# Decay differences of a state-space scan formed on TensorE, one wide relu in place of three

## The edit

TensorE forms the differences of the sums itself: into bank 7, per head, one product with `SEL3` and one accumulating product in which the sums are the stationary operand and `NSEL3`, the negated `SEL3`, is the moving one. One relu of 384 columns without a bias reads that bank. `half_r` now waits for the exponential that reads its bank and not for the relus. Two transposes and two copies that made the bias columns go away.

```diff
--- before.py
+++ after.py
@@ -650,6 +650,7 @@
         X3 = c(SEQ // 2).bitcast(BF16)
         SELR = c(3 * 32)
         SEL3 = c(HEADS // 2).bitcast(BF16)
+        NSEL3 = c(HEADS // 2).bitcast(BF16)
 
         assert c.at <= 32768
         CHUNK = (slice(0, META), slice(META, META + P), slice(META + P, TM))
@@ -781,6 +782,8 @@
                                       ident[32 * r:32 * r + 32, 32 * r:32 * r + HEADS]).then_inc(s("sel"), 1)
             nc.vector.tensor_copy(SELR[0:HEADS, :].rearrange("p (r h) -> p r h", r=3),
                                   ident[0:HEADS, 0:32].unsqueeze(1).to_broadcast([HEADS, 3, 32])).then_inc(s("sel"), 1)
+            dve.wait_ge(s("sel"), 4)
+            nc.vector.tensor_scalar(NSEL3[0:96, :], SEL3[0:96, :], -1.0, None, ALU.mult).then_inc(s("sel"), 1)
             dve.wait_ge(slabs_done, 1 + RING)
             nc.vector.tensor_scalar(DTR[0:HEADS, :], bank[0][0:HEADS, 0:TM], V("dt_bias")[0:HEADS, :], None,
                                     ALU.add).then_inc(up_evac, 1)
@@ -847,10 +850,10 @@
             nc.vector.tensor_copy(TOK[0:META, 0:HEADS], bank[2][0:META, 0:HEADS]).then_inc(s("tok"), 1)
             nc.vector.tensor_copy(TOK[0:META, 3 * HEADS:4 * HEADS], bank[2][0:META, 3 * HEADS:4 * HEADS])\
                 .then_inc(s("tok"), 1)
-            for i in (1, 2, 4, 5, 6):
+            for i in (1, 2, 4):
                 nc.vector.tensor_copy(TOK[:, i * HEADS:(i + 1) * HEADS], bank[2][:, i * HEADS:(i + 1) * HEADS])\
                     .then_inc(s("tok"), 1)
-            dve.wait_ge(s("tok"), 7)
+            dve.wait_ge(s("tok"), 5)
             split_lo(dve, N_Z + 2 + AHEAD, 0, 0, 4)
             split_lo(dve, N_Z + 3 + AHEAD, 0, 0, 4)
 
@@ -954,19 +957,16 @@
                     .then_inc(s("ee"), 1)
                 if k >= 2:
                     act.wait_ge(s("ll"), k - 1)
-                c, g, hh = 1 + k // 8, (k // 2) % 4, k % 2
-                for x in range(3):
-                    hd = g * GH + hh * 3 + x
-                    nc.scalar.activation(DD[:, (k % 2) * 384 + x * P:(k % 2) * 384 + (x + 1) * P],
-                                         bank[2 + k % 2][:, x * P:(x + 1) * P], ACT.Relu, scale=-1.0,
-                                         bias=tok(AC_TOK[c], c)[:, hd:hd + 1]).then_inc(s("dd"), 1)
+                act.wait_ge(s("dif"), k + 1)
+                nc.scalar.activation(DD[:, (k % 2) * 384:(k % 2 + 1) * 384], bank[7][:, 0:384], ACT.Relu, scale=-1.0)\
+                    .then_inc(s("dd"), 1)
 
             decays(0)
             for k in range(4 * GROUPS):
                 q = slice((k % 2) * 384, (k % 2 + 1) * 384)
                 if k + 1 < 4 * GROUPS:
                     decays(k + 1)
-                act.wait_ge(s("dd"), 3 * (k + 1))
+                act.wait_ge(s("dd"), k + 1)
                 if k >= 2:
                     act.wait_ge(s("mm"), k - 1)
                 nc.scalar.activation(LL[:, q], DD[:, q], ACT.Exp, scale=-1.0).then_inc(s("ll"), 1)
@@ -998,7 +998,7 @@
             nc.tensor.matmul(bank[5][0:96, 0:SEQ], SELR[a, :], ACS[a, META:TM], start=True, stop=True)\
                 .then_inc(s("acs_rep"), 1)
             pe.wait_ge(s("dst"), 2)
-            for i, (src, c) in enumerate(((DTT, 0), (DTT, 1), (DTT, 2), (DST, 0), (DST, 1), (ACS, 1), (ACS, 2))):
+            for i, (src, c) in enumerate(((DTT, 0), (DTT, 1), (DTT, 2), (DST, 0), (DST, 1))):
                 last = nc.tensor.transpose(bank[2][0:CW[c], i * HEADS:(i + 1) * HEADS], src[a, CHUNK[c]], i24)
             last.then_inc(s("tok_tr"), 1)
 
@@ -1042,7 +1042,7 @@
 
                 c, g, hh = 1 + k // 8, (k // 2) % 4, k % 2
                 if k >= 2:
-                    pe.wait_ge(s("dd"), 3 * (k - 1))
+                    pe.wait_ge(s("ee"), k - 1)
                 else:
                     pe.wait_ge(s("s1"), GROUPS)
                 for x in range(3):
@@ -1052,6 +1052,20 @@
                                             X3[0:96, (c - 1) * P:c * P], start=True, stop=True)
                 last.then_inc(s("rr"), 1)
 
+            def half_d(k):
+
+                c, g, hh = 1 + k // 8, (k // 2) % 4, k % 2
+                if k:
+                    pe.wait_ge(s("dd"), k)
+                own = X3[0:96, (c - 1) * P:c * P]
+                for x in range(3):
+                    hd = g * GH + hh * 3 + x
+                    o = bank[7][:, x * P:(x + 1) * P]
+                    nc.tensor.matmul(o, SEL3[0:96, hd:hd + 1].to_broadcast([96, P]), own, start=True, stop=False)
+                    last = nc.tensor.matmul(o, own, NSEL3[0:96, hd:hd + 1].to_broadcast([96, P]),
+                                            start=False, stop=True)
+                last.then_inc(s("dif"), 1)
+
             def cb(m):
                 c, g = 1 + m // 4, m % 4
                 if m:
@@ -1061,7 +1075,10 @@
 
             z_pe(pe, 11)
             pe.wait_ge(s("acs_parts"), 5)
+            pe.wait_ge(s("sel"), 5)
+            pe.wait_ge(s("elb"), 1)
             half_r(0)
+            half_d(0)
             half_r(1)
             cb(0)
             sc_pe(pe, K_SC[-1])
@@ -1070,6 +1087,8 @@
                 c, g = 1 + m // 4, m % 4
                 if k + 2 < 4 * GROUPS:
                     half_r(k + 2)
+                if k + 1 < 4 * GROUPS:
+                    half_d(k + 1)
                 if hh and m + 1 < 2 * GROUPS:
                     cb(m + 1)
                 if k in K_SC:
```

## The computation

```python
a_cs = jnp.cumsum(a, axis=-1)
decay_in = jnp.exp(segsum(a))                  # exp(a_cs[l] - a_cs[s]) for s <= l, else 0
cb = jnp.einsum('bclgn,bcsgn->bgcls', Cc, Bc)
y_diag = jnp.einsum('bgcls,bgrcls,bcsgrp->bclgrp', cb, decay_in, x_dt)
...
y_off = jnp.einsum('bclgn,bcgrpn,bgrcl->bclgrp', Cc, prev_states, jnp.exp(a_cs))
return (y_diag + y_off).reshape(b, l, h, p)
```

## Baseline

| | |
|---|---|
| device time of the profiled execution | 1734.6 us |
| its span | 1733.0 us |
| TensorE busy | 1679.4 us (97%) |
| VectorE / ScalarE / GpSimd busy | 1283.6 / 1033.6 / 108.2 us |
| share of TensorE in the chain that ended last | 90% |
| first and last start of the relus (L960) | 142.1 and 186.0 us |
| ScalarE busy from 150 to 180 us | 20.9 of 30 us |
| TensorE's longest wait in the loop: first outputs, for VectorE L905 | 1.5 us |

### One profiled run, no edit

How to read it: one execution, slowest core, us unless ns; L and a number is a source line. 1 busy time by engine, 2 the same in 40 slices (tenths; PEclk the granted TensorE clock), 3 DMA queues, 4 the chain that set the end, 5 groups by cost and what they waited for, 6 DMA issues and landing times.

```text
span 1733.0 us, 34420 instructions
## 1 busy us (share of the span) xinstructions
PE 1679.4 (97%) x10867; PEld 1512.8 (87%) x10867; DVE 1283.6 (74%) x2344; ACT 1033.6 (60%) x1615; POOL 108.2 (6%) x100
## 2 busy tenths in 40 slices
PE   7999999999999999999999999899999998999997
PEld 6998879999999999978888888898888887778886
DVE  6866574699967777767777777789677676877776
ACT  7656454677656666645555555664575566666665
POOL 0014300243200000000000000000000000000000
PEclk9999999999999999999999999999999999999999
DMA  6543256577765454567787777442345553246553
GB/s 205 165 141 107 75 182 218 158 224 236 223 217 180 169 180 170 182 212 241 242 277 242 242 242 239 172 158 98 122 162 192 193 192 128 91 143 204 183 193 108
DMA packets 114412, 316.66 MB, mean 183 GB/s; under 512 B 12752, under 2 KB 45904, under 8 KB 113840
## 3 DMA queue, kind: packets, MB, share of 16 engines
q1 hardware_dynamic: 113504, 311.88, 54.7%
q0 software_dynamic: 848, 4.00, 0.6%
HBM read 296.95 MB, written 18.87 MB: 182 GB/s over the span
## 4 chain that ended last, share of the span: by engine, by line
PE 90%; DVE 4%; ACT 4%; issue 2%; DMA 0%; ACTq 0%; DVEq 0%; SPq 0%
PE bank L260 11%; PE bank L261 11%; PE bank L262 11%; PE bank L325 11%; PE bank L326 10%; PE bank L327 10%; PE bank L281 9%; PE bank L285 5%; PE bank L1380 3%; PE bank L1824 2%; PE bank L317 1%; PE bank L319 1%; PE bank L318 1%; DVE arena L794 1%; ACT whi L236 1%
## 5 line engine op out<-in xcount | busy, mean ns | idle before, releaser
L244 DVE TENSOR_TENSOR wlo<-raw,whi 128x1024 fp32r<-128x1024 f32 x500 | 615.4, 1232 | 151.4 <-ACT whi L236 141.7
L236 ACT ACTIVATE whi<-raw 128x1024 fp32r<-128x1024 f32 x524 | 550.5, 1052 | 43.1 <-PE bank L319 34.8
L260 PE MATMUL bank<-x,whi 128*128 128x256 f32 (+1 forms) x1728 | 507.3, 294 | 7.2 <-ACT arena L696 2.1
L262 PE MATMUL bank<-x,wlo 128*128 128x256 f32 (+1 forms) x1728 | 491.5, 284 | 0.0
L261 PE MATMUL bank<-x,whi 128*128 128x256 f32 (+1 forms) x1728 | 491.1, 284 | 0.0
L260 PEld LDWEIGHTS bank<-x,whi 128*128 128x128 f32 x1728 | 331.2, 192 | 12.4 <-issue 7.6
L261 PEld LDWEIGHTS bank<-x,whi 128*128 128x128 f32 x1728 | 331.7, 192 | 0.1
L262 PEld LDWEIGHTS bank<-x,wlo 128*128 128x128 f32 x1728 | 331.0, 192 | 0.0
L325 PE MATMUL bank<-whi,yhi 128*128 128x512 f32 x816 | 321.8, 394 | 8.4 <-DVE ylo L2300 3.0
L326 PE MATMUL bank<-wlo,yhi 128*128 128x512 f32 x816 | 320.3, 392 | 0.0
L327 PE MATMUL bank<-whi,ylo 128*128 128x512 f32 x816 | 319.8, 392 | 0.0
(11 more groups left out here) (319 smaller groups left out, 1708.3 us busy)
## 6 DMA issues: line engine op xcount, KB each, us to landing
raw<-in_stream SPq DMA_DIRECT2D x524, 512.0 KB, 3.4
act_spill<-h SPq DMA_DIRECT2D x128, 128.0 KB, 3.3
h<-act_spill SPq DMA_DIRECT2D x128, 128.0 KB, 3.2
h<-in_x SPq DMA_DIRECT2D x1, 1024.0 KB, 5.1
arena<-in_keys POOLq DMA_DIRECT2D x1, 1024.0 KB, 6.1
h_spill<-h SPq DMA_DIRECT2D x1, 1024.0 KB, 7.7
arena<-h_spill POOLq DMA_DIRECT2D x1, 1024.0 KB, 6.4
arena<-in_g_final POOLq DMA_DIRECT2D x1, 512.0 KB, 8.2
```

The costliest lines, as they stand in the source:

```text
L236: nc.scalar.activation(whi[:, q * 1024:(q + 1) * 1024], raw[:, q * 1024:(q + 1) * 1024], ACT.Copy).then_inc(hi_ready, 1)
L244: nc.vector.tensor_tensor(wlo[:, q * 1024:(q + 1) * 1024], raw[:, q * 1024:(q + 1) * 1024], whi[:, q * 1024:(q + 1) * 1024].bitcast(F32), ...
L260: nc.tensor.matmul(bank[b][:, 0:T], whi[:, w], xhi[:, x], start=k == 0, stop=False)
L262: last = nc.tensor.matmul(bank[b][:, 0:T], wlo[:, w], xhi[:, x], start=False, stop=k == KT - 1)
```

## Expected

TensorE was taken to bound the kernel and its loop of sixteen half groups. Seven steps without a slab cost 14.7 us, two with one 0.4 each, the ends return 1.5: +14, so 1747.6 us, range 1741 to 1754.

## On the chip

The edit cost 1.4% of the run time.

The changed kernel takes 1759.47 us (median of 4 runs, 1756.59 to 1761.29) against 1734.29 us before: ratio 1.0139, 95% interval 1.0124 to 1.0154. It is 25.2 us slower; +14 us and a range to 1754 us had been forecast. Run once more on another chip, it took 1759.19 us beside 1735.68 us, ratio 1.0126 (1.0106 to 1.0145).

A forecast was written before the change was run, and what follows sets the result against it.

The forecast's parts named there:

- the order of the chain: Loop steps without a projection slab: outputs wait for difference, relu, exponential and mask product in turn, 2.0 us later.
- the sum itself: Whole kernel: 14.7 us for seven steps without a slab, 0.4 each for two with one, less 1.5: +14.
- The loss of a pair of steps: Loop, one step with a projection slab and one without: the next slab starts later, 2.1 us lost per pair.
- the partner step with the slab: Loop step paired with one without a slab: its added products were taken as inside the 14.7 us for seven steps.
- The ends of the loop: Both ends of the loop, where ScalarE is on the path: less relu work may return about 1.5 us.
- The added products: TensorE in the loop: six bf16 products a step at 0.06 us each, 0.36 a step, 5.8 us over sixteen steps.
- ScalarE's relief: ScalarE in the loop: three relus of 383 ns become one of about 0.50 us, saving 0.65 a step, some 10.

## Afterwards

### Why the prediction was wrong

It had the direction and the mechanism, and it missed the size: +14 us with a range of 1741 to 1754 us, against 1759.47 us measured, +25.2.

**The main cause of the measured loss is the order of the chain, and it was foreseen.** The difference of a step is formed one step late, behind the outputs of the step before, and ScalarE takes the next step's relu ahead of this step's exponential. In each step without a slab TensorE then waits for difference, relu, exponential and mask product in turn. The trace shows eight such waits of 13.6 us in all where there was one of 1.5. With that order laid on the old kernel and not a product added, the kernel took 1751.77 us against 1735.66. With the exponential put ahead of the next relu in the changed kernel, all else as it is, it took 1744.26 us in place of about 1759.

**The step that failed is the sum itself: it held every product to full clock.** There was no term for what TensorE's waits do to its clock. From 180 to 210 us the granted clock is 0.83 where it had been 1.00 up to 200 us: after a late wait comes a spell of over three microseconds at the 1.2 GHz level, and a pair of steps, one with a slab and one without, takes 10.1 us where it takes 8.25 us at full clock. With the waits filled with useless products the kernel took 1752.49 us in place of 1759.19, and the granted clock was 1.00 from 140 to 220 us. That is about 7 us, 5.0 of them between the first and the last outputs of the loop, against 11 us missed. With 7 us more the sum would have been +21.

**The loss of a pair of steps was right, in part by luck.** It was forecast that a pair would take 2.1 us longer. At full clock it takes 8.25 us after and 6.14 us before. But two terms were off and cancelled. From the start of `half_r` to the outputs of the step 2.58 us were reckoned and 2.32 measured. The largest part of this is the mask product, which takes 0.56 us there and was put at 0.67, its mean over the old loop. And of the six products in the partner step with the slab only 0.1 us was counted, where they take 0.33.

**The ends of the loop gave nothing back.** The forecast took off 1.5 us for them. The last wait grew from 1.5 to 2.7 us instead: the last mask product stands behind a slab's short convolution on VectorE, which came later itself. That is about 2.7 us of the miss.

**The added products cost less by themselves than the 5.8 us named for them,** which did not enter the sum as a term of its own. Alone in the old kernel they cost 3 us, ratio 1.0018 (1.0009 to 1.0028). Six of them take 0.33 us against 0.36 forecast, and the last wait absorbs 0.5 us of their time.

**ScalarE's relief was taken too high, and from the wrong cause.** The forecast had 0.65 us a step and 10 us in all, from three times the mean of one relu. But three in a row overlap and took 0.88 us, so the relus fell from 14.2 to 7.9 us, 0.4 us a step. Most of that is the bias column: without it, three narrow relus take 0.61 us in place of 0.88, and the wide one 0.49. It changed nothing in the sum: in the old loop ScalarE was off the path, and for the new chain the wide relu was reckoned at 0.50 us.

About 2 us stay open: a spell at half clock just before the loop, in both traces of the changed kernel and not in all traces of kernels that are the same up to there.

### What to carry to other kernels

When an operation is moved to another engine, write down for each step which result it waits for and how many steps ahead its input stands; the instructions saved count for nothing if a loop that ran a step ahead now runs in step. An engine queue in strict order deserves the first look: here, two lines exchanged on ScalarE gave back 15 of 25 us. And where TensorE begins to wait again and again in a dense stretch, put a term for spells at half clock behind the waits into the sum, here 1.7 us each, and say that not every wait brings one.

### What the runs showed of the hardware

- In the changed kernel four waits of TensorE of 1.70 us were each followed by a spell at a granted clock of 0.5, and three of 1.37 us, near 152, 160 and 169 us, were not. The first three spells lost 1.7 us each; the fourth is twice as long, and TensorE waits through 2.7 us of it. The length of the wait alone does not decide: with three narrow relus on the same bank one wait of 1.49 us was followed by a spell and one of 1.82 us was not, and with the order alone laid on the old kernel one of 1.86 us was not. The Trainium skill, "TensorE: Matmul & The Clock Gate", section "A second HAM failure mode: psum-queue depth-cycling", tells of a kernel in which short idle times between groups of matmuls make the clock go back and forth between its two levels. This trace agrees, with 0.83 over each ten microseconds from 180 to 210 us.
- 112 products that nobody reads, laid into TensorE's waits, made the kernel about 7 us faster (1752.49 beside 1759.19 us).
- A relu of 128x128 from a PSUM bank takes 277 ns without a bias column and 377 ns with one (medians of 48). The Trainium skill, "ScalarE: Activation LUTs", section "What ACT_TABLE_LOAD costs", puts each per-partition pointer operand at about 93 ns. The traces agree, with 100 ns.
- Six bf16 products of 96x128 by 128 columns, with alternating stationary operands, follow each other at 0.055 us, and both orders of the operands, spread column as stationary or as moving, take the same (236 and 237 ns for one, on the mean).
